# The delta rule's per-head matrices as pairs of 64x64 tiles instead of block-diagonal 128x128

## The chip, the cores and the metric

One core of a Trainium2 chip runs the whole kernel. The metric is the device time in microseconds (us) of one execution, the median of several. Engines: PE is TensorE (matmul), PEld its weight loads, DVE is VectorE, ACT is ScalarE, POOL is GpSimd, SP issues the weight transfers.

## The reference

Two layers over a sequence of T = 256 tokens of width 2048, all in float32. The first layer's mixer is one wide input projection whose columns feed retention heads and 16 RWKV-7 heads of 64 channels. The change touches only the RWKV-7 recurrence:

```python
def step(S, inp):                       # per head, S is 64x64
    r_t, w_t, k_t, v_t, kk_t, a_t = inp
    sa = jnp.einsum('bhvk,bhk->bhv', S, kk_t)
    S = (S * w_t[:, :, None, :]
         - jnp.einsum('bhv,bhk->bhvk', sa, kk_t * a_t)
         + jnp.einsum('bhv,bhk->bhvk', v_t, k_t))
    return S, jnp.einsum('bhvk,bhk->bhv', S, r_t)
```

After it come a head norm, a bonus term, a gate, the output projection and an MLP; the second layer (a gated linear recurrence and an MLP) and a final norm follow.

## The kernel before, in words

The kernel is written for the five engines by hand: each runs its own instruction stream in the order of the code, and semaphores join them. Every float32 weight is split into `w_hi` (ACT, L199) and `w_lo` (DVE, L204), and a "part" (`multiply_part`, L215 to L217) is three wide matmuls of 512 columns on PE. The names below are those of the profile's rows.

The recurrence is computed per block of two heads (128 channels, one head on partitions 0 to 63, the other on 64 to 127), `RW_BLOCKS` = 8 blocks, one after the other, in `rwkv_pe`, `rwkv_act`, `rwkv_dve` and `rwkv_pool`. The 256 tokens are four chunks of 64. Within a block:

1. products: `kappa`, `beta`, `key`, `rho` (the vectors of the recurrence, scaled by the decays) are multiplied with each other per chunk, which gives the 64x64 token-by-token matrices `A`, `seen_v`, `seen_y`. `v`, `key` and `beta` are also transposed into token order (`v_tok`, `key_tok`, `beta_tok`).
2. levels: the inverse of the triangular matrix `I + A` is built by doubling. Each of the levels 1 to 5 is: PE multiplies `level_a` (A masked to the level, by POOL at L856) with the inverse (`y`), DVE subtracts the result from the identity (`beta_bd`, L903), PE multiplies again twice (the inverse and its transpose; level 5 only once), ACT copies one result out (`inv_t`, L980) and DVE the other (`key_bd`, L924).
3. chunks: for each chunk in turn, a right-hand side (`rhs_u`), the solution `u` (`u_bd`), the new state (`state`, DVE L938/L940) and the output. The state goes from chunk to chunk.

Two 64x64 matrices, one per head, are held as one 128x128 tile with zeros off the diagonal (`v_bd`, `beta_bd`, `key_bd`, ... of shape 128 x 4 chunks x 128), so that one 128x128 float32 matmul (`mm`, L768, which the profile shows as two PE passes) does both heads. Zeros are written once, at the start.

While the short chain of a block runs, PE also computes the retention part of the input projection: `more(pe, p, parts, m)` (L1021) puts `m` of the block's 32 wide parts between two steps of the recurrence. The splits of the weights (`split_hi`, `split_lo`) are spread over the ACT and DVE code of the same block in the same way. Norm, gate and bonus of the block before (`pe_mean`, `pe_variance`, `dve_affine`, ...) and the vectors of the block behind (`pe_front_lora`, `pe_front_sum`, `dve_front_kk`, `dve_front_keys`, ...) fill the rest.

Of the kernel before, what the change touches and what calls it, by code (L numbers as in the profile page):

```python
# [11 lines left out]
P = 128  # L12
# [34 lines left out]
CIDENT, CONES, CLEVEL, CSTRICT, CINCL, CSEG = 0, 128, 256, 256 + 128 * LEVELS, 384 + 128 * LEVELS, 448 + 128 * LEVELS  # L47
# [4 lines left out]
def trunk(nc, x_in, params, consts, cossin, rdecay, ev_w_in, ev_w_out, rw_w2, rw_a2, rw_g2, od_w_in, gx_w, ga_w,  # L52
          od_w_out, ff_w1, ff_w2, final_norm, out):
    ctx = ExitStack()
    with ctx:
# [39 lines left out]
        low, shared_end = lasting.at, lasting.at + 94592  # L95
# [27 lines left out]
        def diagonal(name):  # L123
            return rw(name, [P, NCHUNK, P])

        v_bd, beta_bd, key_bd = (diagonal(n) for n in ("v_bd", "beta_bd", "key_bd"))
        seen = rw("seen", [P, NCHUNK, P + CHUNK])
        kappa_bd, rho_in = seen[:, :, 0:P], seen[:, :, P:P + CHUNK]
        v_tok, key_tok, beta_tok = (diagonal(n) for n in ("v_tok", "key_tok", "beta_tok"))
        level_a, inv_t, seen_v = (diagonal(n) for n in ("level_a", "inv_t", "seen_v"))  # L130
        seen_y = rw("seen_y", [P, 2, NCHUNK, CHUNK])
        state = rw("state", [P, 2, P])
        scaled, rhs_u, u_bd = (rw(n, [P, P]) for n in ("scaled", "rhs_u", "u_bd"))
# [25 lines left out]
        tp_seen = tp_pair[1][:, :, 0:2 * (P + CHUNK)].rearrange("p b (c n) -> p b c n", c=2)  # L159
# [470 lines left out]
        def rwkv_zero(dve):  # L630

            for t in (v_bd, beta_bd, key_bd, kappa_bd):
                dve.memset(t[:, :, :], 0.0).then_inc(sem("rw_zeroed"), 1)
# [33 lines left out]
        def rwkv_prepare_act(act):  # L667

            once(act, "rw_zeroed", 11)
# [9 lines left out]
        def dve_front_mix(dve, q):  # L679

            if not isinstance(q, int) or q:
                dve.wait_ge(sem("kappa_ready"), 7 * q)
                dve.wait_ge(sem("bonus_in"), q)
# [36 lines left out]
        def dve_front_keys(dve, q):  # L720

            dve.wait_ge(sem("decay_ready"), 2 * q + 2)
            for a, b in HEADS:
                dve.tensor_tensor(beta_bd[a, :, b], chunks(b_t[a]), chunks(em_t[a]), ALU.mult).then_inc(sem("kappa_ready"), 1)
            for a, b in HEADS:
                dve.tensor_tensor(key_bd[a, :, b], chunks(km_t[a]), chunks(em_t[a]), ALU.mult).then_inc(sem("kappa_ready"), 1)
# [3 lines left out]
        def dve_front_kappa(dve, q):  # L730

            for a, b in HEADS:
                dve.tensor_tensor(kappa_bd[a, :, b], chunks(kk_t[a]), decay[a, :, 0:CHUNK], ALU.mult).then_inc(sem("kappa_ready"), 1)
# [134 lines left out]
        def rwkv_dve(dve, p, norm, front):  # L868
# [9 lines left out]
            if front:  # L878
                dve_front_mix(dve, q)
# [981 lines left out]
```

## Time and profile before

| | before |
|---|---|
| median of 3 runs | 2441.64 us (2440.25 to 2447.41) |
| the profiled execution | 2441.53 us |
| its span | 2439.8 us |
| PE busy | 2389.9 us, 98% |
| DVE busy | 1525.0 us, 63% |
| ACT busy | 1126.0 us, 46% |
| POOL busy | 254.9 us, 10% |
| granted PE clock | 9 of 10 tenths or more in all 40 slices |

The profile names an instruction by its line, the engine, and output <- inputs. Ends of matmuls are modelled: two matmuls in a row overlap in it, so the cost of one in a stream is read from start to start. A float32 matmul is two rows or a "x2"; here one such half is called a pass. `xT_both`, `w_hi` and `w_lo` in a row mean a wide matmul of the projection; `tp_pair` and `acc_pair` are the two halves of PSUM. An operand of the rw region may be named by the tensor that it is a view of (`seen` holds kappa and rho, `con` the constant masks and the identity, `stg`, `extra` and `junk` the vectors).

### The profile page before, as it was taken

The numbers are of one execution on the slowest core, as the hardware profiler recorded it, in microseconds if no ns is written. First come the engines' busy times: TensorE is split into PE (matmuls) and PEld (weight loads), VectorE is DVE, ScalarE is ACT, GpSimd is POOL, SyncE is SP. The second block draws the span as 40 slices with busy tenths as digits, with TensorE's granted clock in tenths as the row PEclk, the third lists the DMA queues.
The fourth block names the chain that finished last, engine by engine and source line by source line (L and its number), as shares of the span: only waits on it lengthen the run. The fifth ranks groups of instructions, "written<-read, shape, count | busy, mean of one in ns | idle before, by whom it ended". The sixth has DMA issues, their size and how long they took to land.

```text
span 2439.8 us, 33574 instructions
## 1 busy us (share of the span) xinstructions
PE 2389.9 (98%) x12422; PEld 2045.4 (84%) x12422; DVE 1525.0 (63%) x1697; ACT 1126.0 (46%) x1429; POOL 254.9 (10%) x184
## 2 busy tenths in 40 slices
PE   7999999999999999999999999989999999999998
PEld 6878888888788888888888888878888888888886
DVE  5467777776566557557566566775665664665664
ACT  5454444544454444344444445765443443443443
POOL 0001123342001001001000000230000000000001
PEclk9999999999999999999999999999999999999999
DMA  7652222333565565565556565545665655556654
GB/s 221 189 148 82 87 87 88 88 88 97 171 180 185 200 191 182 198 189 186 194 180 199 187 201 172 179 146 184 181 195 193 184 191 196 183 190 194 189 193 156
DMA packets 215435, 411.33 MB, mean 169 GB/s; under 512 B 13264, under 2 KB 19792, under 8 KB 215184
## 3 DMA queue, kind: packets, MB, share of 16 engines
q1 hardware_dynamic: 213888, 407.07, 53.4%
q0 software_dynamic: 1424, 2.49, 0.3%
q8 instruction: 92, 1.51, 0.3%
q14 instruction: 31, 0.25, 0.0%
HBM read 407.41 MB, written 2.10 MB: 168 GB/s over the span
## 4 chain that ended last, share of the span: by engine, by line
PE 87%; DVE 2%; ACT 2%; issue 1%; POOL 0%; ACTq 0%; DVEq 0%
PE acc_pair L215 16%; PE acc_pair L217 16%; PE acc_pair L216 16%; PE acc_pair L231 10%; PE tp_pair L231 10%; PE tp_pair L768 6%; PE tp_pair L233 5%; PE acc_pair L233 5%; PE acc_pair L768 2%; PE tp_pair L356 1%; PE acc_pair L1570 1%; PE tp_pair L1570 1%; DVE stg L715 1%; ACT w_hi L199 0%; ACT L760 0%
## 5 line engine op out<-in xcount | busy, mean ns | idle before, releaser
L204 DVE TENSOR_TENSOR w_lo<-raw,w_hi 128x1024 fp32r<-128x1024 f32 (+1 forms) x760 | 1029.5, 1360 | 734.0 <-ACT w_hi L199 727.5
L199 ACT ACTIVATE w_hi<-raw 128x1024 fp32r<-128x1024 f32 (+1 forms) x760 | 800.1, 1055 | 907.9 <-PE acc_pair L217 580.0
L231 PE MATMUL acc_pair<-xT_both,w_hi 128*128 128x512 f32 x1024 | 320.7, 394 | 4.6 <-issue 3.2
L231 PE MATMUL tp_pair<-xT_both,w_hi 128*128 128x512 f32 x1024 | 317.2, 391 | 0.0
L215 PE MATMUL acc_pair<-w_hi,xT_both 128*128 128x512 f32 (+1 forms) x736 | 305.2, 415 | 4.3 <-DVE w_lo L204 4.3
L217 PE MATMUL acc_pair<-w_hi,xT_both 128*128 128x512 f32 (+1 forms) x736 | 285.5, 388 | 0.0
L216 PE MATMUL acc_pair<-w_lo,xT_both 128*128 128x512 f32 (+1 forms) x736 | 284.7, 387 | 0.0
L215 PE MATMUL acc_pair<-w_hi,hidA_hi 128*128 128x512 f32 x640 | 252.1, 394 | 6.3 <-DVE hidA_lo L1604 6.3
L216 PE MATMUL acc_pair<-w_lo,hidA_hi 128*128 128x512 f32 x640 | 251.2, 393 | 0.0
L217 PE MATMUL acc_pair<-w_hi,hidA_lo 128*128 128x512 f32 x640 | 250.8, 392 | 0.0
L215 PE MATMUL acc_pair<-w_hi,hidB_hi 128*128 128x512 f32 x640 | 250.6, 392 | 0.0
L217 PE MATMUL acc_pair<-w_hi,hidB_lo 128*128 128x512 f32 x640 | 249.1, 389 | 0.0
L216 PE MATMUL acc_pair<-w_lo,hidB_hi 128*128 128x512 f32 x640 | 249.0, 389 | 0.0
L231 PEld LDWEIGHTS tp_pair<-xT_both,w_hi 128*128 128x128 f32 x1024 | 192.3, 188 | 43.9
L328 POOL TENSOR_TENSOR stg<-stg,rstd_row 128x1024 f32<-128x1024 f32 x32 | 76.8, 2401 | 1339.2 <-DVE stg L411 1339.2
L233 PE MATMUL tp_pair<-xT_both,w_lo 128*128 128x256 f32 x1024 | 206.3, 283 | 0.0
L233 PE MATMUL acc_pair<-xT_both,w_lo 128*128 128x256 f32 x1024 | 204.5, 282 | 0.0
L231 PEld LDWEIGHTS acc_pair<-xT_both,w_hi 128*128 128x128 f32 x1024 | 176.5, 190 | 27.9 <-issue 5.4
L233 PEld LDWEIGHTS acc_pair<-xT_both,w_lo 128*128 128x128 f32 x1024 | 176.0, 190 | 20.0
L217 PEld LDWEIGHTS acc_pair<-w_hi,xT_both 128*128 128x128 f32 x736 | 138.8, 189 | 28.6
L215 PEld LDWEIGHTS acc_pair<-w_hi,xT_both 128*128 128x128 f32 x736 | 139.7, 190 | 26.1 <-DVE xT_both L421 3.8
L233 PEld LDWEIGHTS tp_pair<-xT_both,w_lo 128*128 128x128 f32 x1024 | 158.9, 191 | 0.0
(245 smaller groups left out, 2656.9 us busy)
## 6 DMA issues: line engine op xcount, KB each, us to landing
raw<-in_ff_w SPq DMA_DIRECT2D x512, 512.0 KB, 3.8
raw<-in_ev_w_in SPq DMA_DIRECT2D x112, 512.0 KB, 3.7
raw<-in_od_w_in SPq DMA_DIRECT2D x64, 512.0 KB, 4.5
raw<-in_ev_w_out SPq DMA_DIRECT2D x32, 512.0 KB, 3.7
raw<-in_od_w_out SPq DMA_DIRECT2D x32, 512.0 KB, 3.6
raw<-in_ev_w_in SPq DMA_DIRECT2D x8, 288.0 KB, 5.9
x<-in_x_in SPq DMA_DIRECT2D x4, 512.0 KB, 7.4
gate_w<-in_gx_w SPq DMA_DIRECT2D x8, 256.0 KB, 2.8
```

Of the source, the lines that this page charges most:

```text
L199: act.activation(w_hi[:, j % RING, :, 0:wide], raw[:, j % RING, :, 0:wide], ACT.Copy).then_inc(hi_ready, 1)
L204: dve.tensor_tensor(w_lo[:, j % RING, :, 0:wide], raw[:, j % RING, :, 0:wide], w_hi[:, j % RING, :, 0:wide], ALU.subtract).then_inc(lo_rea ...
L215: nc.tensor.matmul(o, hi[:, tok], wh, start=(kt == 0), stop=False)
L216: nc.tensor.matmul(o, hi[:, tok], wl, start=False, stop=False)
L217: last = nc.tensor.matmul(o, lo[:, tok], wh, start=False, stop=(kt == KT - 1))
L231: nc.tensor.matmul(o[:, :], w_hi[:, j % RING, kt % KU, c * P:(c + 1) * P], both, start=(kt == 0), stop=False)
L233: last = nc.tensor.matmul(o[:, T:2 * T], w_lo[:, j % RING, kt % KU, c * P:(c + 1) * P], xT_both[:, kt, 0, :], start=False, stop=(kt == KT ...
L328: pool.tensor_tensor(by_tile(hid_sum), by_tile(hid_sum), row, ALU.mult).then_inc(scaled_ready, 1)
L356: last = nc.tensor.transpose(tp[2 * b + c // 2][0:s.shape[1], (c % 2) * T + h * P:(c % 2) * T + (h + 1) * P], s, ident)
L715: own(dve.reciprocal(nrm_t, nrm_t))
L768: return nc.tensor.matmul(out, lhsT, rhs, start=first, stop=last)
L1570: last = nc.tensor.matmul(odd_gate_banks(v, n)[i][:, jh * T:(jh + 1) * T], gate_w[:, n % 2, i, ih, jh * P:(jh + 1) * P], conv[:, 2 * n + i ...
```

## The change

Every per-head matrix is held in 64 columns (128 partitions x 4 chunks x 64, head 0 on the upper partitions, head 1 on the lower), without the zeros. A product is now two matmuls, each of 64 partitions into 64 partitions, one for each head:

```diff
+        def mm_heads(out, lhsT, rhs, first=True, last=True):
+
+            for h in (slice(0, CHUNK), slice(CHUNK, P)):
+                done = mm(out[h], lhsT[h], rhs[h], first, last)
+            return done
```

The products take beta (and key) against kappa and rho together, and the transposes become multiplications by an identity of 64 columns (`eye`):

```diff
-                last = nc.tensor.transpose(tp[0][:, c * P:(c + 1) * P], v_bd[:, c, :], ident)
+                last = mm_heads(in_chunks(tp[3][:, :])[:, c, :], beta_in[:, c, :], seen[:, c, :, :].rearrange("p a n -> p (a n)"))
...
-                mm(tp[1][:, c * P:(c + 1) * P], kappa_bd[:, c, :], beta_bd[:, c, :])
-                mm(acc[1][:, c * CHUNK:(c + 1) * CHUNK], beta_bd[:, c, :], rho_in[:, c, :])
-                last = mm(tp_seen[:, c // 2, c % 2, :], key_bd[:, c, :], seen[:, c, :])
...
+                last = mm_heads(in_chunks(tp[2][:, :])[:, c, :], key_in[:, c, :], seen[:, c, :, :].rearrange("p a n -> p (a n)"))
+            last.then_inc(sem("products_done"), 1)
+            pe.wait_ge(sem("v_ready"), p + 1)
+            for c in range(NCHUNK):
+                last = mm_heads(chunks(tp[0][:, 0:T])[:, c, :], v_in[:, c, :], eye)
...
+            for i, t in enumerate((key_in, beta_in)):
+                for c in range(NCHUNK):
+                    last = mm_heads(chunks(tp[1][:, i * T:(i + 1) * T])[:, c, :], t[:, c, :], eye)
```

The levels and the chunks keep their products, each `mm` turned into `mm_heads`; the wide parts between them move a little (3 between `y` and the next product, none between two levels). POOL masks all five levels at once, early, before its own rotation steps instead of between them:

```diff
             for l in range(1, LEVELS):
-                more(pe, p, parts, 1)
                 pe.wait_ge(sem("level_ready"), 5 * p + l)
-                pe.wait_ge(sem("inv_t_ready"), LEVELS * p + l)
+                pe.wait_ge(sem("inv_ready"), LEVELS * p + l)
                 for c in range(NCHUNK):
-                    last = mm(tp[2][:, c * P:(c + 1) * P], level_a[:, c, :], inv_t[:, c, :])
+                    last = mm_heads(chunks(tp[2][:, 0:T])[:, c, :], level_a[:, l, c, :], inv[:, c, :])
                 last.then_inc(sem("y_done"), 1)
-                more(pe, p, parts, 2)
+                more(pe, p, parts, 3)
...
+            pool.wait_ge(sem("a_ready"), p + 1)
             for l in range(1, LEVELS):
...
+                pool.tensor_tensor(level_a[:, l, :, :], a_t, over_chunks(CLEVEL + l * CHUNK, CHUNK), ALU.mult)\
                     .then_inc(sem("level_ready"), 1)
```

The copies of ACT and DVE shrink with the matrices (256 columns instead of 512 for four chunks, 64 instead of 128 for one), and the two halves of a head-wise DVE or ACT operation become one. ACT's square for the block behind moves from ahead of the levels to behind the copy of level 1:

```diff
-                act.activation(rhs_u[:, :], tp[2][:, 0:P], ACT.Copy).then_inc(sem("rhs_ready"), 1)
+                act.activation(rhs_u[:, :], tp[2][:, 0:CHUNK], ACT.Copy).then_inc(sem("rhs_ready"), 1)
...
-            for a, b in HEADS:
-                dve.tensor_tensor(beta_bd[a, :, b], chunks(b_t[a]), chunks(em_t[a]), ALU.mult).then_inc(sem("kappa_ready"), 1)
+            dve.tensor_tensor(beta_in[:, :, :], chunks(b_t), chunks(em_t), ALU.mult).then_inc(sem("kappa_ready"), 1)
...
                 if l == 1:
                     split_hi(act, g, 4)
                     if front:
+                        act_front_square(act, q)
                         act_front_tanh(act, q)
```

PE's loop over the blocks 1 to 6 is written out (the other engines keep theirs), and the four memsets of the diagonal tiles at the start are gone:

```diff
-                with eng.Fori(1, LAST) as p:
+                for p in range(1, LAST):
                     rwkv_pe(eng, p, True, True, [0, 0])
```

How this stands in PE's stream. Before, in a block of the loop, from `y` of level 1 to `y` of level 2 (`beta_bd` is the identity less `y` here, `key_bd` the inverse; two rows of the same product stand for its four chunks):

```order
L768 MATMUL tp_pair<-inv_t,level_a 128x128 [waits inv_t_ready]
L768 MATMUL tp_pair<-inv_t,level_a 128x128 x3
...
L217 MATMUL acc_pair<-w_hi,xT_both 128x512
L768 MATMUL tp_pair<-beta_bd,key_bd 128x128 [waits w_ready]
L768 MATMUL tp_pair<-beta_bd,key_bd 128x128 x3
L768 MATMUL tp_pair<-key_bd,beta_bd 128x128 x4
L215 MATMUL acc_pair<-w_hi,xT_both 128x512
L216 MATMUL acc_pair<-w_lo,xT_both 128x512
L217 MATMUL acc_pair<-w_hi,xT_both 128x512
```

After, PE at the same place (`w_inv` is the identity less `y`, `inv` and `inv_t` the inverse and its transpose):

```order
L773 MATMUL tp_pair<-inv,level_a 64x64 [waits inv_ready,level_ready,seen_ready]
L773 MATMUL tp_pair<-inv,level_a 64x64 x7
...
L228 MATMUL acc_pair<-w_hi,xT_both 128x512
L773 MATMUL tp_pair<-w_inv,inv_t 64x64 [waits w_ready]
L773 MATMUL tp_pair<-w_inv,inv_t 64x64 x7
L773 MATMUL tp_pair<-inv_t,w_inv 64x64 x8
L773 MATMUL tp_pair<-inv,level_a 64x64 [waits inv_ready,level_ready]
L773 MATMUL tp_pair<-inv,level_a 64x64 x7
```

Four matmuls of 128x128 have become eight of 64x64 each time, and the wide part that stood between the last product of a level and the first of the next is gone from there: `y` of level 2 now waits for ACT's copy (`inv_ready`) with only the second product in between.

The same engine in the chunk loop, from the second chunk's `u` to the third chunk's right-hand side, before:

```order
L768 MATMUL tp_pair<-rhs_u,inv_t 128x128 [waits rhs_ready]
...
L768 MATMUL tp_pair<-v_tok,key_tok 128x128 [waits u_ready]
L768 MATMUL tp_pair<-u_bd,beta_tok 128x128
L768 MATMUL tp_pair<-seen,state 128x64
L768 MATMUL tp_pair<-seen_y,v_tok 128x64
L768 MATMUL tp_pair<-seen_y,u_bd 128x64
L768 MATMUL tp_pair<-state,seen 128x128 [waits state_ready]
L768 MATMUL tp_pair<-v_tok,seen_v 128x128
```

and after (`tokens` holds key and beta in token order, `by_key` and `by_beta` the masked products, `u_neg` is minus u):

```order
L773 MATMUL tp_pair<-rhs_u,inv_t 64x64 [waits rhs_ready]
L773 MATMUL tp_pair<-rhs_u,inv_t 64x64
...
L773 MATMUL tp_pair<-v_tok,tokens 64x64 [waits u_ready]
L773 MATMUL tp_pair<-v_tok,tokens 64x64
L773 MATMUL tp_pair<-u_neg,tokens 64x64 x2
L773 MATMUL tp_pair<-seen,state 64x64 x2
L773 MATMUL tp_pair<-by_key,v_tok 64x64 x2
L773 MATMUL tp_pair<-by_beta,u_neg 64x64 x2
L773 MATMUL tp_pair<-state,seen 64x64 [waits state_ready]
```

The order of the steps is the same, and so are the waits for ACT (`rhs_ready`, `u_ready`) and DVE (`state_ready`); each product is now a pair.

## Rows read from the trace of the kernel before

**Rows 1.** The page: busy time by engine, the busy tenths and granted clock in 40 slices.

```profile
PE 2389.9 (98%) x12422; PEld 2045.4 (84%) x12422; DVE 1525.0 (63%) x1697; ACT 1126.0 (46%) x1429; POOL 254.9 (10%) x184
PEclk9999999999999999999999999999999999999999
```

**Rows 2.** One tile's instructions: `v_tok`, copied once in each block (first and last start).

```profile
L965 ACT ACTIVATE v_tok<-tp_pair x8: 594/595/597, 180.9 to 532.8; 128x512 f32<-128x512 f32 x8
```

**Rows 3.** Busy time by stretch, two blocks: PE, PEld, DVE, ACT, POOL, clock, DMA, GB/s.

```profile
331.50:381.80 50.30, 49.81 (x322) 44.41 (x321) 37.61 (x66) 23.50 (x43) 9.25 (x10) 1.00 0.31 92
432.00:482.40 50.40, 49.91 (x322) 44.50 (x321) 39.95 (x65) 23.61 (x43) 20.59 (x21) 1.00 0.30 86
```

**Rows 4.** Timeline, PE, level 1 of a block: start, us, line, tiles [idle before].

```profile
343.86 0.39 PE L217 MATMUL acc_pair<-w_hi,xT_both 128*128 128x512 f32 x1
344.09 1.05 PE L768 MATMUL tp_pair<-beta_bd,key_bd 128*128 128x128 f32 x8
344.98 1.06 PE L768 MATMUL tp_pair<-key_bd,beta_bd 128*128 128x128 f32 x8
345.79 0.48 PE L215 MATMUL acc_pair<-w_hi,xT_both 128*128 128x512 f32 x1
```

**Rows 5.** Timeline, PE, from one block into the next.

```profile
379.00 0.39 PE L217 MATMUL acc_pair<-w_hi,xT_both 128*128 128x512 f32 x1
379.24 0.60 PE L1031 MATMUL tp_pair<-con,v_bd 128*128 128x128 f32 x4
379.67 0.60 PE L768 MATMUL acc_pair<-stg,con 128*128 128x256 f32 x2
380.11 0.38 PE L768 MATMUL tp_pair<-beta_bd,seen 128*128 128x128 f32 x2
380.33 0.33 PE L768 MATMUL acc_pair<-seen,beta_bd 128*128 128x64 f32 x2
380.50 0.54 PE L768 MATMUL tp_pair<-seen,key_bd 128*128 128x192 f32 x2
380.88 0.38 PE L768 MATMUL tp_pair<-beta_bd,seen 128*128 128x128 f32 x2
```

**Rows 6.** Timeline, PE, the chunk loop: second and third chunk.

```profile
369.34 0.49 PE L768 MATMUL tp_pair<-rhs_u,inv_t 128*128 128x128 f32 x2 [0.22 <-ACT rhs_u L999]
...
370.36 0.38 PE L768 MATMUL tp_pair<-v_tok,key_tok 128*128 128x128 f32 x2
...
371.42 0.48 PE L768 MATMUL tp_pair<-state,seen 128*128 128x128 f32 x2
...
375.02 0.49 PE L768 MATMUL tp_pair<-state,seen 128*128 128x128 f32 x2 [0.22 <-DVE state L940]
```

**Rows 7.** Groups by line and form, one block (331.5 to 381.8): count, busy, mean ns.

```profile
L215 PE MATMUL acc_pair<-w_hi,xT_both 128*128 128x512 f32 x32 | 14.9, 465 | 0.0
L768 PE MATMUL tp_pair<-inv_t,level_a 128*128 128x128 f32 x40 | 5.3, 275 | 0.0
```

**Rows 8.** Timeline, DVE, the chunk loop.

```profile
371.01 0.35 DVE L940 SCALAR_TENSOR_TENSOR state<-tp_pair,decay_end,scaled 128x128 f32<-128x128 f32 x1 [1.67 <-PE tp_pair L768]
371.71 1.75 DVE L715 RECIPROCAL stg<-stg 128x256 f32<-128x256 f32 x1
374.61 0.35 DVE L940 SCALAR_TENSOR_TENSOR state<-tp_pair,decay_end,scaled 128x128 f32<-128x128 f32 x1
```

**Rows 9.** Timeline, ACT, level 1 and level 2, and the first two chunks.

```profile
345.18 0.60 ACT L980 ACTIVATE inv_t<-tp_pair 128x512 f32<-128x512 f32 x1 [3.81 <-PE tp_pair L768]
...
349.92 0.60 ACT L980 ACTIVATE inv_t<-tp_pair 128x512 f32<-128x512 f32 x1 [1.05 <-PE tp_pair L768]
...
366.17 0.28 ACT L1001 ACTIVATE u_bd<-tp_pair 128x128 f32<-128x128 f32 x1 [0.81 <-PE tp_pair L768]
...
369.03 0.26 ACT L999 ACTIVATE rhs_u<-tp_pair 128x128 f32<-128x128 f32 x1
...
377.99 0.38 ACT L1013 ACTIVATE stg<-tp_pair 128x256 f32<-128x256 f32 x1 [1.04 <-PE tp_pair L768]
```

More of the change, by code:

```diff
@@ L1041, in rwkv_pe @@
+            last.then_inc(sem("tokens_done"), 1)
             pe.wait_ge(stg_written, 2 * (RET_STG + p))
             more(pe, p, parts, 3)
[L1043 to L1046 removed]
             if norm:
                 pe_variance(pe, p - 1)
[L1049 to L1050 removed]
@@ L1051, in rwkv_pe @@
[L1051 to L1058 removed]
+            pe.wait_ge(sem("inv_start"), p + 1)
@@ L1059, in rwkv_pe @@
+            pe.wait_ge(sem("tokens_ready"), 2 * p + 2)
+            for c in range(NCHUNK):
+                last = mm_heads(chunks(tp[1][:, 0:T])[:, c, :], inv_t[:, c, :], eye)
+            last.then_inc(sem("inv_done"), 1)
+            more(pe, p, parts, 2)
             if front:
                 pe_front_lora(pe, p + 1)
-            pe.wait_ge(sem("tokens_ready"), 3 * p + 2)
+            pe.wait_ge(sem("seen_ready"), p + 1)
             for l in range(1, LEVELS):
-                more(pe, p, parts, 1)
@@ L1070, in rwkv_pe @@
+                if l == 4 and front:
+                    pe_front_sum(pe, p + 1)
                 pe.wait_ge(sem("w_ready"), 5 * p + l)
                 if l > 1:
-                    pe.wait_ge(sem("inv_ready"), 4 * p + l - 1)
+                    pe.wait_ge(sem("inv_t_ready"), 4 * p + l - 1)
                 for c in range(NCHUNK):
-                    last = mm(tp[1][:, c * P:(c + 1) * P], key_bd[:, c, :], beta_bd[:, c, :])
-                last.then_inc(sem("inv_t_done"), 1)
+                    to = chunks(tp[1][:, 0:T])[:, c, :]
+                    if l < LEVELS - 1:
+                        last = mm_heads(to, inv_t[:, c, :], w_inv[:, c, :])
+                    else:
+                        last = mm_heads(to, w_inv[:, c, :], inv_t[:, c, :])
@@ L1076, in rwkv_pe @@
+                last.then_inc(sem("inv_done"), 1)
                 if l < LEVELS - 1:
                     for c in range(NCHUNK):
-                        last = mm(tp[0][:, c * P:(c + 1) * P], beta_bd[:, c, :], key_bd[:, c, :])
-                    last.then_inc(sem("inv_done"), 1)
-                if l == 3 and front:
-                    pe_front_sum(pe, p + 1)
-            pe.wait_ge(sem("tokens_ready"), 3 * p + 3)
+                        last = mm_heads(chunks(tp[0][:, 0:T])[:, c, :], w_inv[:, c, :], inv_t[:, c, :])
+                    last.then_inc(sem("inv_t_done"), 1)
@@ L1086, in rwkv_pe @@
                     pe.wait_ge(sem("state_ready"), 3 * p + c)
-                    mm(tp[2][:, 0:P], kappa_bd[:, c, :], s, last=False)
-                mm(tp[2][:, 0:P], seen_v[:, c, :], v, first=(c == 0)).then_inc(sem("rhs_done"), 1)
+                    mm_heads(tp[2][:, 0:CHUNK], kappa_in[:, c, :], s, last=False)
+                mm_heads(tp[2][:, 0:CHUNK], seen_v[:, c, :], v, first=(c == 0)).then_inc(sem("rhs_done"), 1)
+                more(pe, p, parts, 1)
                 if c == 0:
```

186 lines of the change are left out of this document (81 added, 105 removed).

## Prediction

> **What bounds the kernel now.** I read the page first: PE is busy 98% of the span, the others 63% and less, and the granted clock stands at the full level in every slice [rows 1]. So time can only be won where PE's own work shrinks. Next I placed the change. `v_tok` is written once per block, eight times from 180.9 to 532.8 us, so a block takes (532.8 - 180.9) / 7 = 50.3 us and the stage that the change touches is 8 x 50.3 = 402 us, a sixth of the span [rows 2]. The view by stretches shows one block from inside: PE 49.8 of 50.3 us, DVE 37.6 (39.9 in the blocks where POOL also rotates), ACT 23.5, DMA a third busy [rows 3]. The reader is to see that PE bounds this stage too, and that DVE is next, with 12 us of slack per block.
>
> **What PE does in a block.** Ends of matmuls are modelled, so I price by starts. A wide matmul follows the one before by 0.23 us (343.86 to 344.09), and four 128x128 products, eight passes, take 344.09 to 344.98 and 344.98 to 345.79, 0.85 us on average with the step to the wide work and 0.89 among themselves, which is 0.11 us a pass [rows 4]. Four transposes take 0.43 us, again 0.11 each; a product of 256 columns 0.44 for two passes; one chunk's three products 0.77 us [rows 5]. Five products of the chunk loop, two of 128 columns and three of 64, take 370.36 to 371.42, 1.06 us, or 0.21 each [rows 6]: a 64-column product costs as much as one of 128. So a pass costs 0.11 us whether it streams 128 columns or 64; under 128 columns something other than streaming sets the pace. The sum for one block:
>
> - 96 wide matmuls (32 each of L215 to L217 [rows 7]) x 0.23 = 22.1
> - 8 products of 256 columns (norm, LoRA, bonus), 16 passes, 3.4 to 3.5
> - 16 transposes x 0.11 = 1.8
> - products, 4 x 0.77 = 3.1
> - levels: 14 groups of four products, 112 passes x 0.11 = 12.4
> - chunk loop: 28 products, 56 passes x 0.11 = 6.2
>
> 49.1 us, and with some 1.3 us of waits it is the 50.3 measured. The last four lines, 23.5 us, are what the change rewrites.
>
> **What replaces it.** Counted in pairs (one `mm_heads`, two matmuls, four passes of 64 columns): 16 pairs for the transposes, 56 in the levels, 28 in the chunk loop, 100 together, and 8 pairs of 128 columns for the products. No row has a tile of 64x64, so the price of a pair is the unknown on which all hangs. Below: the two heads work at once in different corners of the array and a pass of 64 columns by 64 weights costs half of 0.11; a pair then costs 2 x 0.055 = 0.11 us. Middle: half-price passes but one after the other, 4 x 0.055 = 0.22, exactly what the 128x128 product costs now. Above: every pass costs 0.11 however small, as the 64-column ones do now [rows 6], 0.43 a pair. I take 0.11: the two matmuls of a pair share no partition of input or output and no semaphore stands between them. The step from a pass of 0.11 to 0.055 is the weaker half of this choice, since the rows show no pass under 0.11, but those passes all load 128 columns of weights, and the tiles load 64.
>
> The Trainium skill, "TensorE: Matmul & The Clock Gate" (LDWEIGHTS), says that a weight load's time follows its columns, columns / 1.2 GHz, which is 107 ns for 128 and 53 for 64. The flat 0.11 us of [rows 6] agrees with it for 128 columns. It also says that a load overlaps a running matmul of another tile only if the row group differs, which the two heads' do. If the loads themselves still take turns, the sum is that of the middle price.
>
> At 0.11 the rewritten work is 100 x 0.11 + 8 x 0.22 = 12.9 us where it was 23.5: PE loses 10.6 us per block.
>
> **What comes back.** (1) Waits in the chunk loop. From `kappa` of the third chunk to that of the fourth PE takes 371.42 to 375.02, 3.6 us, and ends in a wait for DVE [rows 6]; DVE goes from one `state` to the next through a reciprocal of 1.75 us and two more steps, 371.01 to 374.61, 3.6 us too, and this chain hardly shrinks (to about 3.4) [rows 8]. Likewise the second `rhs_u` stands on ACT 2.9 us behind `u_bd` (a weight split, a table load, a root), 366.17 to 369.03, and PE waits for it already, 0.22 us [rows 9, 6]. PE's own work in each of these two laps falls by 0.9, so what it saves there it mostly waits: I count the loop at 11.7 us against 13.4, which gives 1.4 us back. (2) `y` of the next level now follows at once: ACT starts its copy 0.2 us behind the product's last pass (344.98 to 345.18) and 256 columns take 0.38 us, against 0.45 of PE work in between: 0.2 us with the hand-over, at 4 places, 0.8 us [rows 4, 9]. (3) Going over from 128x128 to tiles and back. The new order has 16 runs of tiles in a block (products and transposes 1, inverse 1, levels 6, chunk loop 8), so 32 changes. Below, nothing: rows show no gap between shapes of full size. Above: a pass is 0.275 us long end to end [rows 7], so a full drain costs at most 0.28 each, 9.0 us, of which some 1.5 lies in front of waits that are there anyway. I take 0.11, one pass's pace not hidden: 3.5 us, less 0.6 for such places, 2.9 us.
>
> The Trainium skill, "TensorEngine Tiling (Array Packing)" (Key Properties), says that a change of tiling mode drains TensorE, while different tiles load and multiply in parallel. No row here shows either. With the drain at its full 0.28 the block would gain 10.6 - 2.2 - 7.5 = 0.9 us, and the sum would be 2434 us.
>
> **What costs nothing.** POOL's masks now all run behind `a_ready`; the other transposes, five wide parts and the norm products of PE lie between that and the first `y`, and five masks of half the size fit into these. ACT's square goes behind level 1's copy and adds 0.5 us there: ACT had 1.05 us of idle time ahead of level 2's copy [rows 9], and PE's shorter level (4.1 instead of 4.75 us) eats most of that; if it is gone, level 2 waits some 0.2 us once a block. DVE's and ACT's copies of four chunks go from 512 to 256 columns (ACT 0.60 to 0.38 us [rows 9]); since both have slack, that is cover only. In blocks 4 to 7 POOL's 12 rotation steps now stand in one row and slow DVE's splits there; DVE's slack of 10 us and more per block [rows 3] covers that. PE's written-out loop: the turn of the loop shows no gap (379.00 to 379.24 is a usual step [rows 5]), so nothing is won; more code to fetch, on a DMA that is a third busy, and nothing lost.
>
> **Sum.** 10.6 - 1.4 - 0.8 - 2.9 = 5.5 us per block, 44 us for eight. The profiled execution took 2441.5 us, which is the median of the runs (2441.6). 2441.5 - 44 = 2397.5, say 2398.
>
> **The rivals.**
> - *The tiles don't overlap* (the change doesn't do what it says): a pair costs 0.22. The products then cost 8 x 0.44 = 3.5, the transposes 3.5, levels and chunks what they cost now: +2.1 us, and 3.3 for the changes of shape, 5.4 a block, +43: 2485 us. For it: a transpose of one pass becomes a pair of four, and no row shows two matmuls at once. Against it: disjoint halves. It decides from about 0.165 us a pair, where the gain is nil.
> - *Each pass has a floor of 0.11 us*, that of issuing or loading whatever the width: 0.43 a pair, 108 x 0.43 = 46.4 against 23.5, and 3.5 more: +26.4 us a block, 2653 us. For it: 64 columns cost as much as 128 [rows 6]. Against it: these all have the weights of 128 columns, which would explain them alone.
> - *Tiles overlap, but changes of shape or half overlap eat it*: 0.28 a change, or a pair near 0.16: 2425 to 2450 us.
>
> **How the numbers follow.** 0.50 for the forecast (own range 2374, with free changes of shape, to 2434, with full drains), 0.25 for no overlap, 0.08 for the floor, 0.17 for the half-eaten gain. A measurement of this kernel tells about 0.3% (7 us) from no change. Faster: 0.50 and 0.10 of the third rival, 0.60. Same: 0.05. Slower: 0.25 + 0.08 + 0.02, 0.35. The range leaves out the floor and the outermost tails: 2374 to 2492.
>
> **What would show it.** The start of one pair to the start of the next inside a level: 0.11, 0.22 or 0.43 us. The four `w_inv` products, now 0.89 us, at 0.45. The step between the last tile and the first wide matmul against the 0.23 of two wide ones, for the change of shape. Waits for `state` and `rhs_u` of about 1 us each in the chunk loop, and 0.2 ahead of each `y`. A block of 44.8 us. The forecast is wrong if a pair costs over 0.165 us, or if PE waits more than 6 us a block.

## The result, and the profile after

The changed kernel takes 2434.41 us (2431.68 to 2435.77, 8 runs) where the kernel before takes 2441.39 us (2438.98 to 2447.41) on the same chip: a ratio of 0.9971, 95% interval 0.9962 to 0.9980. It is faster by 7 us; the forecast was 44. The profiled executions differ by 9.6 us (2441.5 and 2431.9).

The page of the kernel after, against [rows 1], and one tile's instructions, against [rows 2]:

```profile
PE 2362.7 (97%) x14214; PEld 1976.4 (81%) x14214; DVE 1475.5 (61%) x1645; ACT 1098.6 (45%) x1405; POOL 237.5 (10%) x184
L968 ACT ACTIVATE v_tok<-tp_pair x8: 384/385/385, 183.2 to 516.4; 128x256 f32<-128x256 f32 x8
```

PE still bounds the kernel and is 27 us less busy. A block now takes (516.4 - 183.2) / 7 = 47.6 us instead of 50.3, so the stage gains, but 2.7 us a block and not 5.5. To see where in the program the time was won and lost, take three tiles as marks: the first matmul on `hidB_hi` starts the output projection behind the RWKV stage, the first on `gate_w` the second layer's gate, and the last on `hidA_hi` stands at the end of the second MLP. Start of the first and of the last matmul on each, PE, before and then after:

```profile
L215 PE MATMUL acc_pair<-w_hi,hidB_hi x640: 389/389/582, 581.1 to 2427.2; 128*128 128x512 f32 x160
L1570 PE MATMUL tp_pair<-conv,gate_w x64: 377/379/379, 1482.0 to 1574.0; 128*128 128x256 f32 x64
L215 PE MATMUL acc_pair<-w_hi,hidA_hi x640: 389/389/775, 615.0 to 2416.3; 128*128 128x512 f32 x160
```

```profile
L226 PE MATMUL acc_pair<-w_hi,hidB_hi x640: 388/390/587, 560.9 to 2417.0; 128*128 128x512 f32 x160
L1569 PE MATMUL tp_pair<-conv,gate_w x64: 377/380/380, 1460.3 to 1552.3; 128*128 128x256 f32 x64
L226 PE MATMUL acc_pair<-w_hi,hidA_hi x640: 388/390/775, 594.6 to 2406.1; 128*128 128x512 f32 x160
```

At the end of the RWKV stage the new kernel is 20.2 us ahead (581.1 to 560.9), at the start of the second layer's gate 21.7 us (1482.0 to 1460.3), at the end of the second MLP only 10.2 us (2416.3 to 2406.1). So there are two losses against the forecast: 24 us inside the stage (20.2 won instead of 44), and 11.5 us (21.7 - 10.2) far behind it, in the second layer.

**Inside a block.** Timeline, PE, level 1 of the same block, against [rows 4]:

```profile
332.50 0.39 PE L228 MATMUL acc_pair<-w_hi,xT_both 128*128 128x512 f32 x1
332.82 0.68 PE L773 MATMUL tp_pair<-w_inv,inv_t 64*64 64x64 f32 x16
333.34 0.63 PE L773 MATMUL tp_pair<-inv_t,w_inv 64*64 64x64 f32 x16
334.08 0.68 PE L773 MATMUL tp_pair<-inv,level_a 64*64 64x64 f32 x16
334.69 0.50 PE L226 MATMUL acc_pair<-w_hi,xT_both 128*128 128x512 f32 x1
```

And one lap of the chunk loop, against [rows 6]:

```profile
357.30 0.33 PE L773 MATMUL tp_pair<-state,seen 64*64 64x64 f32 x4
...
358.24 0.40 PE L228 MATMUL acc_pair<-w_hi,xT_both 128*128 128x512 f32 x1
358.57 0.33 PE L773 MATMUL tp_pair<-rhs_u,inv_t 64*64 64x64 f32 x4
358.83 0.50 PE L226 MATMUL acc_pair<-w_hi,xT_both 128*128 128x512 f32 x1
359.17 0.39 PE L227 MATMUL acc_pair<-w_lo,xT_both 128*128 128x512 f32 x1
...
359.89 0.28 PE L773 MATMUL tp_pair<-u_neg,tokens 64*64 64x64 f32 x4
360.01 0.28 PE L773 MATMUL tp_pair<-seen,state 64*64 64x64 f32 x4
360.12 0.28 PE L773 MATMUL tp_pair<-by_key,v_tok 64*64 64x64 f32 x4
360.24 0.28 PE L773 MATMUL tp_pair<-by_beta,u_neg 64*64 64x64 f32 x4
360.90 0.33 PE L773 MATMUL tp_pair<-state,seen 64*64 64x64 f32 x4 [0.37 <-DVE state L944]
```

Read starts, not durations. Pairs in a row (359.89, 360.01, 360.12, 360.24) are 0.115 us apart: the two heads' matmuls do overlap, as forecast. But a single pair between two wide parts, 358.24 to 359.17, takes 0.93 us, where wide + pair + wide at their own pace would take 0.23 + 0.115 + 0.23 = 0.575: entering and leaving the tile shape costs 0.355 us a run (0.10 ahead of the tiles, 0.145 behind them, 0.11 behind the first wide matmul). The forecast had 0.22, and thought a sixth of it hidden (0.6 of 3.5). In the level, `y` starts 0.74 us behind the product ahead of it instead of 0.46, since it waits for ACT's copy: 0.28 us, four times a block.

The block rebuilt from these rows: 22.1 (wide) + 3.4 (256 columns) + 100 x 0.115 + 8 x 0.23 = 13.3 (tiles) + 16 x 0.355 = 5.7 (shape) + 4 x 0.28 = 1.1 (`y`) + some 1.5 (waits in the chunk loop; the steps over the pace in the rows of this block come to 1.4) = 47.1 us. The blocks 1 to 3 measure 47.2.

**In the later blocks.** Blocks 4 to 6 take 48.9 us. Busy time by stretch, one of each kind, against [rows 3]; PE's longest wait in the second; and the DVE work that ends just ahead of it, beside POOL's. The three operations of L698 and those of L638 are the mix (`dve_front_mix`):

```profile
321.30:368.90 47.60, 46.50 (x556) 35.53 (x552) 31.41 (x59) 20.60 (x40) 7.70 (x10) 1.00 0.34 98
416.50:464.10 47.60, 44.88 (x539) 34.26 (x536) 34.69 (x59) 19.59 (x39) 18.25 (x21) 1.00 0.32 93
430.61 0.68 PE L773 MATMUL tp_pair<-w_inv,inv_t 64*64 64x64 f32 x16 [1.61 <-DVE w_inv L905]
```

```profile
425.84 0.88 DVE L638 TENSOR_TENSOR stg<-z 128x255 f32 x1
427.59 2.63 DVE L698 SCALAR_TENSOR_TENSOR z<-stg,par,z 128x256 f32 x3
430.15 0.41 DVE L905 TENSOR_TENSOR w_inv<-con,tp_pair 128x256 f32<-128x256 f32 x1
425.53 1.78 POOL L1256 TENSOR_TENSOR z<-ret_tok,z 128x256 f32<-128x256 f32 x2
427.28 3.52 POOL L1256 TENSOR_TENSOR ret_tok<-ret_tok,z 128x256 f32<-128x256 f32 x4
```

In block 3, where POOL has no tensor work beside them, the same two DVE lines take 0.41 (329.73) and 1.26 us (330.52). DVE is 34.7 of 47.6 us busy, so it has slack over the block, and yet PE waits 1.6 us, because the slack doesn't lie ahead of this `w_inv`.

A part of the change that neither its description nor the forecast names bears on this. In the kernel before, the mix stood at the head of DVE's block, ahead of the masks of the products, where POOL did nothing beside it; the change moved it to directly ahead of the first `w_inv`. DVE, before:

```profile
435.44 1.27 DVE L689 SCALAR_TENSOR_TENSOR z<-stg,par,z 128x256 f32 x3
436.63 0.42 DVE L884 TENSOR_TENSOR seen_v<-tp_pair,con 128x256 f32<-128x256 f32 x1
```

Block 0 shows the new place without POOL's rotation. There DVE has a weight split and the mix between the masks and `w_inv`, and PE has its longest wait of the stage:

```profile
190.26 0.88 PE L773 MATMUL tp_pair<-w_inv,inv_t 64*64 64x64 f32 x16 [3.04 <-DVE w_inv L905]
```

Behind it the granted clock is at its lower level (1.2 instead of 2.4 GHz) for a while: 0.67 on the mean from 192 to 195 us, where the kernel before has 1.00 (190 to 195). No run below takes this wait away.

**In the second MLP.** PE runs a loop of its own there (L242 is in it). The page's line for it, before and after, and the first instruction behind a turn of that loop, with the stretch around it (after):

```profile
L231 PE MATMUL acc_pair<-xT_both,w_hi 128*128 128x512 f32 x1024 | 320.7, 394 | 4.6 <-issue 3.2
```

```profile
L242 PE MATMUL acc_pair<-xT_both,w_hi 128*128 128x512 f32 x1024 | 322.8, 397 | 12.1 <-issue 12.1
1922.91 1.22 PE L242 MATMUL acc_pair<-xT_both,w_hi 128*128 128x512 f32 x2 [4.97 <-issue]
1923.93 1.06 PE L242 MATMUL tp_pair<-xT_both,w_hi 128*128 128x512 f32 x2
1924.79 1.05 PE L242 MATMUL acc_pair<-xT_both,w_hi 128*128 128x512 f32 x2
1917.00:1931.00 14.00, 9.03 (x41) 7.72 (x41) 6.76 (x6) 3.09 (x4) 2.34 (x1) 0.76 0.34 103
```

PE stands still for 4.97 us at 1917.9 and 5.08 us at 2101.9, waiting for nothing that the profile shows, and behind it the granted clock is at its lower level for a while: 0.76 in that stretch, and 0.86 us between matmul pairs that take 0.46 at the full one. The change touched nothing in this loop. What else differs is that PE's block loop is written out and the program longer. Length alone is not all of it: the first MLP is built by the same lines, and its two turns cost 0.81 and 1.20 us before and 1.00 and 1.03 after.

### The profile page after: what moved, and what is told of

It reads as the page before. It is cut to its first block, busy times and chain, and to the rows that moved or that the text cites. A ratio compares the mean times of both kernels' runs of the same rounds, so it can differ in the third digit from the quotient of the medians.

```text
span 2430.2 us, 36910 instructions
## 1 busy us (share of the span) xinstructions
PE 2362.7 (97%) x14214; PEld 1976.4 (81%) x14214; DVE 1475.5 (61%) x1645; ACT 1098.6 (45%) x1405; POOL 237.5 (10%) x184
## 4 chain that ended last, share of the span: by engine, by line
PE 92%; DVE 3%; issue 2%; ACT 2%; POOL 0%; DMA 0%; DVEq 0%; SPq 0%; ACTq 0%
PE acc_pair L226 19%; PE acc_pair L227 18%; PE acc_pair L228 18%; PE acc_pair L242 10%; PE tp_pair L242 10%; PE tp_pair L244 5%; PE acc_pair L244 5%; PE tp_pair L773 5%; PE acc_pair L773 1%; PE tp_pair L367 1%; DVE stg L724 1%; PE acc_pair L1569 1%; PE tp_pair L1569 1%; DVE w_lo L215 0%; ACT L766 0%
## 5 line engine op out<-in xcount | busy, mean ns | idle before, releaser
L215 DVE TENSOR_TENSOR w_lo<-raw,w_hi 128x1024 fp32r<-128x1024 f32 (+1 forms) x760 | 1014.8, 1339 | 764.3 <-ACT w_hi L210 758.0
L242 PE MATMUL acc_pair<-xT_both,w_hi 128*128 128x512 f32 x1024 | 322.8, 397 | 12.1 <-issue 12.1
L242 PE MATMUL tp_pair<-xT_both,w_hi 128*128 128x512 f32 x1024 | 319.4, 393 | 0.0
L242 PEld LDWEIGHTS tp_pair<-xT_both,w_hi 128*128 128x128 f32 x1024 | 193.5, 189 | 44.0
L242 PEld LDWEIGHTS acc_pair<-xT_both,w_hi 128*128 128x128 f32 x1024 | 177.9, 191 | 35.4 <-issue 12.9
```

The costliest lines, as they stand in the source:

```text
L215: dve.tensor_tensor(w_lo[:, j % RING, :, 0:wide], raw[:, j % RING, :, 0:wide], w_hi[:, j % RING, :, 0:wide], ALU.subtract).then_inc(lo_rea ...
L242: nc.tensor.matmul(o[:, :], w_hi[:, j % RING, kt % KU, c * P:(c + 1) * P], both, start=(kt == 0), stop=False)
```

## The experiments

All ratios are to the kernel before, on the same chip, with 95% intervals.

### PE's block loop written out, alone

```diff
-                with eng.Fori(1, LAST) as p:
+                for p in range(1, LAST):
                     rwkv_pe(eng, p, True, True, [0, 0])
```

> The kernel before with one edit: PE's loop over the blocks 1 to 6 of the recurrence is written out, as in the changed kernel; no tiles of 64x64. Theory A (the stalls of 5 us at the two turns of the second MLP's loop, seen in the changed kernel, come from the longer code of PE): the same stalls appear here, the time is 8 to 12 us above the kernel before (about 2451 us), and the blocks still take 50.3 us each. Theory B (the stalls come with the tiles or with the changed timing of transfers): no stall above 1.5 us, and the time is that of the kernel before within 3 us.

Measured on the kernel before with this edit alone: 2451.67 us (2449.89 to 2451.91), ratio 1.0043 (1.0029 to 1.0056): 10.7 us over the 2441.01 of the kernel before on that chip. Its blocks take what they took; the rows behind the turns of the second MLP's loop changed:

```profile
1940.19 0.72 PE L231 MATMUL acc_pair<-xT_both,w_hi 128*128 128x512 f32 x2 [1.19 <-issue]
1944.36 0.59 PE L231 MATMUL tp_pair<-xT_both,w_hi 128*128 128x512 f32 x1 [3.22 <-issue]
1938.00:1950.00 12.00, 7.60 (x32) 6.26 (x31) 5.73 (x5) 3.09 (x4) 2.34 (x1) 0.72 0.38 118
```

A standstill at each turn again, here in two pieces (1.10 and 2.92 us at the other turn), and the same fall of the clock. From the start of the gate (1481.3) to the last matmul on `hidA_hi` (2424.5) this kernel takes 8.9 us more than the one before; the changed kernel takes 11.5 more. So at least 8.9 of the 11.5 us do not come from the tiles, but from the line on which the forecast said "nothing lost".

### PE's MLP loop written out too

```diff
-            with eng.Fori(0, QUARTERS - 1) as q:
+            def turn(q):
...
+            if role == "pe":
+                for q in range(QUARTERS - 1):
+                    turn(q)
+            else:
+                with eng.Fori(0, QUARTERS - 1) as q:
+                    turn(q)
```

`turn(q)` holds the loop's body as it was.

> The changed kernel with one edit: PE's loop over the quarters of both MLPs is written out too (three turns each), so that PE has no loop turns there. Theory A (PE waits for its instructions where a loop turns back): the four waits by issue (1.0, 1.0, 5.0, 5.1 us) vanish, with the slow clock behind the long ones, and the time falls by 12 to 16 us to about 2420 us. Theory B (PE waits for code whether it jumps or not, since there is more of it): the waits move to other places and the time stays within 4 us of 2434 us.

> The kernel before with PE's loop over the quarters of both MLPs written out, nothing else. Theory A (loop turns cost PE what the trace shows there): four waits of 0.8 to 1.5 us vanish, the time falls by 3 to 5 us to about 2437 us; the tiles' own gain is then the distance from this kernel to the changed one with the same edit, some 17 to 20 us. Theory B: no change within 2 us.

On the changed kernel: 2415.95 us (2413.72 to 2416.99), ratio 0.9896 (0.9881 to 0.9911). On the kernel before (block loop kept): 2435.09 us (2434.39 to 2435.85), ratio 0.9976 (0.9967 to 0.9986). Without turns no wait by issue is left, and the clock holds:

```profile
1917.00:1929.00 12.00, 12.00 (x71) 10.57 (x70) 10.46 (x8) 6.57 (x8) 2.40 (x1) 1.00 0.59 173
```

The written-out loop gives 5.9 us to the kernel before (2441.01 on that chip) and some 18 to the one after: the turns cost about 12 us more in the latter, the 11.5 seen above. Both gains are a little over what was expected (3 to 5, and 12 to 16). Freed of the turns, the change is worth 2435.1 - 2416.0 = 19.1 us, within the 17 to 20 expected. That is what the tiles bring together with the new order of the work around them, and what follows is measured against these 2416 us.

### The two heads one after the other

```diff
-                for c in range(NCHUNK):
-                    last = mm_heads(chunks(tp[2][:, 0:T])[:, c, :], level_a[:, l, c, :], inv[:, c, :])
+                for h in (slice(0, CHUNK), slice(CHUNK, P)):
+                    for c in range(NCHUNK):
+                        last = mm(chunks(tp[2][:, 0:T])[h, c, :], level_a[h, l, c, :], inv[h, c, :])
```

The same in the other groups of the levels; the rest is the changed kernel.

> The changed kernel with the order inside each group of the levels turned: the four chunks of head 0, then the four of head 1, instead of the two heads in turn; the same 64x64 matmuls in the same groups. Theory A (a pair costs 0.115 us because two neighbours in the stream, one of each head, run at once): a group of eight 64x64 matmuls takes about 0.9 us instead of 0.46, the 14 groups of a block 6 us more, the block 53.5 instead of 47.6 us and the kernel about 2482 us. Theory B (no overlap, each pass simply costs 0.029 us whatever its neighbour): a group still takes 0.46 us and the time is that of the changed kernel, about 2434 us.

Measured: 2454.59 us (2451.88 to 2455.74), ratio 1.0055 (1.0039 to 1.0070), 20 us slower than the changed kernel.

```profile
341.29 0.79 PE L773 MATMUL tp_pair<-w_inv,inv_t 64*64 64x64 f32 x13
341.87 0.27 PE L773 MATMUL tp_pair<-inv_t,w_inv 64*64 64x64 f32 x1
341.92 0.22 PE L773 MATMUL tp_pair<-w_inv,inv_t 64*64 64x64 f32 x1
...
342.82 0.93 PE L773 MATMUL tp_pair<-inv,level_a 64*64 64x64 f32 x16
343.68 0.50 PE L226 MATMUL acc_pair<-w_hi,xT_both 128*128 128x512 f32 x1
```

Sixteen passes and the way out of them take 0.86 us (342.82 to 343.68) instead of 0.61. So part of the pace is the overlap of the two heads, and in these rows it comes only between neighbours in the stream: the rows of two products interleave (341.87, 341.92) only where the last passes of one meet the first of the next, in the other head. But apart, a pass takes 0.045 us (thirteen from 341.29 to 341.87, 0.58 us), well under 0.11: a small tile is cheap by itself, and a pair is 0.18 us without overlap, not the 0.22 behind the 48 us that were expected. At 0.18 the 14 groups would still cost 3.6 us more a block, 29 in all; the blocks 1 to 3 grew by 2.6 (47.2 to 49.8), since two products interleave at their seam and the longer product covers half of the wait of `y`. That makes the 20 us.

### One more run of tiles per level

```diff
                 for c in range(NCHUNK):
+                    if c == 2:
+                        more(pe, p, parts, 1)
                     last = mm_heads(chunks(tp[2][:, 0:T])[:, c, :], level_a[:, l, c, :], inv[:, c, :])
                 last.then_inc(sem("y_done"), 1)
-                more(pe, p, parts, 3)
+                more(pe, p, parts, 2)
```

> Base: the changed kernel with PE's MLP loops written out (2415.95 us). Edit: in each of the five levels the group y is cut in two halves of two chunks, and one of the three wide parts behind it is put between them. The same matmuls, but PE goes to tiles and back five times more per block. Theory A (going into tiles and back costs PE about 0.34 us together, 0.17 each way): 5 x 0.34 = 1.7 us a block, 13.6 us in all, about 2430 us. Theory B (a change of shape is free and the gaps seen are the waits for ACT and DVE): the same time as the base within 3 us. With the full pipeline drained each way, 0.55 us together, it would be 2438 us.

> The control for the run with y in halves: the kernel before with PE's MLP loops written out (2435.1 us), and the same cut of y in two halves with a wide part between them, all at 128x128, so no change of tile shape. Theory A and B both expect the same time within 2 us; if it rises by several us, the cut itself costs something (y_done comes 0.7 us later) and has to be taken off the other run.

On the changed kernel with the MLP loop written out: 2426.43 us (2426.16 to 2428.22), ratio 0.9941 (0.9928 to 0.9955), 10.5 us more for the same work (13.6 were expected). The blocks 1 to 3 go from 47.19 to 49.05 us, 1.86 for five more runs: 0.37 a run, against the 0.355 read from single rows. In full-size shapes the same cut gave 2450.75 us (2450.21 to 2452.11), 15.7 more; that is no clean control, since only one wide part was left behind `y` and PE then waits for DVE:

```profile
349.71 0.40 PE L217 MATMUL acc_pair<-w_hi,xT_both 128*128 128x512 f32 x1
350.28 1.16 PE L775 MATMUL tp_pair<-beta_bd,key_bd 128*128 128x128 f32 x8 [0.18 <-DVE beta_bd L910]
```

0.57 us where 0.23 is the pace. The cut by itself costs nothing there: from the first half of `y` through the wide part to the second half takes 1.13 us (347.67 to 348.80), four passes at 0.11 and three wide matmuls at 0.23. The tile kernel, with two parts behind its `y`, shows no wait at this place (338.11 to 338.43, the 0.32 of any change of shape), so its price is the shape's: full-size shapes pay for the cut only through that wait.

### Where the waits in the block sit

Four edits, each on top of the MLP loop written out. First DVE's `dve_front_kk` (the reciprocal chain) from between the second and third `state` to behind the last:

```diff
-                if c == 1 and front:
-                    dve_front_kk(dve, front_own, q)
             if front:
+                dve_front_kk(dve, front_own, q)
                 dve_front_keys(dve, q)
```

> Base as before (changed kernel, PE's MLP loops written out, 2415.95 us). Edit: DVE's reciprocal and two more steps for the block behind (dve_front_kk) stand behind the state of the third chunk instead of ahead of it. Theory A (PE waits 0.3 to 0.5 us per block for DVE's chain from the second state to the third, which the change left at 3.6 us): that wait goes, PE's lap from the third kappa to the fourth falls from 3.6 to about 3.1 us, seven blocks, 3 to 4 us, about 2412 us. Theory B (the lap is bound by PE's own work and changes of shape): no change, or slower by what kappa_ready of the next block comes later.

Measured 2412.59 us (2411.51 to 2414.36), ratio 0.9882 (0.9867 to 0.9897): 3.4 better, which is no more than the interval is wide; the trace decides. The lap that the forecast priced at 3.6 us (356.77 to 360.37 without this edit) is now 3.26, 0.34 less in each of seven blocks, 2.4 of the 3.4 us:

```profile
356.81 0.33 PE L780 MATMUL tp_pair<-state,seen 64*64 64x64 f32 x4
360.07 0.33 PE L780 MATMUL tp_pair<-state,seen 64*64 64x64 f32 x4
```

Then (without that edit) a wide part back ahead of `y` in the levels 2 to 5, to cover ACT's copy:

```diff
             for l in range(1, LEVELS):
+                if l > 1:
+                    more(pe, p, parts, 1)
...
-                more(pe, p, parts, 3)
+                more(pe, p, parts, 3 if l == 1 else 2)
```

> Base as before (2415.95 us). Edit: one of the three wide parts of levels 2 to 5 goes back to where the kernel before had it, ahead of y. It hides ACT's copy of the inverse (0.28 us of waiting at each of four places) and costs one more run of tiles each (0.34 us by theory A). Theory A: 4 x (0.34 - 0.28) x 8 = +2 us, no gain from hiding the wait. Theory B (changes of shape are free): 4 x 0.28 x 8 = 9 us faster.

Measured 2416.39 us (2415.63 to 2420.17), ratio 0.9904 (0.9889 to 0.9919): no difference. The cover saves 0.28 us of waiting and costs one more run of tiles, 0.36; that is the same within the noise.

On `kk_later`, ACT's root to the second chunk and its copy of `v` to the first:

```diff
                     if front:
-                        act_front_root(act, q)
+                        act_front_v(act, q)
                 if c == 1 and front:
-                    act_front_v(act, q)
+                    act_front_root(act, q)
```

> Base: the run with DVE's steps later (2412.6 us). Edit: ACT's root with its table load goes from the first to the second chunk, and the copy of v from the second to the first. Theory A (PE's lap from the first to the second u waits for ACT: rhs_u starts 2.8 us behind u_neg, PE 0.2 to 0.3 us late): that wait goes, 0.2 us x 7, 1 to 2 us faster, about 2411 us. Theory B (the lap is PE's own work): same time.

Measured 2412.65 us (2412.43 to 2413.38), ratio 0.9883 (0.9866 to 0.9899): the wait for the second `rhs_u` is gone from the trace and a block is 46.7 instead of 46.87 us, which is too little for the median.

And on `kk_later`, the wide part between the right-hand side and `u` of the chunks 3 and 4 taken to behind `u`, which makes two runs of tiles fewer:

```diff
-                more(pe, p, parts, 1)
+                if c < 2:
+                    more(pe, p, parts, 1)
...
-                more(pe, p, parts, 1)
+                more(pe, p, parts, 1 if c < 2 else 2)
```

> Base: the run with DVE's steps later (2412.6 us). Edit: in chunks 2 and 3 the wide part between the right-hand side and u goes behind u, so that PE stays in tiles and each block has 14 runs of tiles instead of 16. Theory A (a run costs 0.32 us, and ACT's copy without cover about 0.5 us): 2 x (0.5 - 0.32) x 8 = 3 us slower, about 2415.5 us. Theory B (the changes of shape are what the chunk loop is bound by, and a run costs more than the hand-over): faster.

Measured 2416.44 us (2415.70 to 2417.58), ratio 0.9897 (0.9880 to 0.9913): 3.8 worse, and a block goes from 46.87 to 47.27 us, 3.2 us for eight. The run saved (0.36) is less than the wait for ACT that it had covered: `rhs_u` starts 0.61 us behind the pair ahead of it, where the pace is 0.115, so this hand-over costs 0.5 us.

```profile
358.02 0.28 PE L780 MATMUL tp_pair<-v_tok,by_key 64*64 64x64 f32 x4
358.63 0.33 PE L780 MATMUL tp_pair<-rhs_u,inv_t 64*64 64x64 f32 x4 [0.33 <-ACT rhs_u L1005]
```

### POOL's rotation moved off DVE's mix

On `root_later`: POOL waits for the first `y` ahead of its twelve steps, or before each three of them for the next `y`.

```diff
             if turns is not None:
+                pool.wait_ge(sem("y_done"), 5 * p + 1)
                 for i in range(12):
                     rotate_step(pool, turns + i // 6, i % 6)
```

```diff
                 for i in range(12):
+                    if i % 3 == 0:
+                        pool.wait_ge(sem("y_done"), 5 * p + i // 3 + 1)
                     rotate_step(pool, turns + i // 6, i % 6)
```

> Question: blocks 4 to 7 take 48.4 us each here and blocks 1 to 3 take 46.7; the one place where they differ in PE's chain of waits is the first w_inv of a block, for which PE waits 1.6 us in blocks 4 to 6, while POOL's twelve rotation steps (1.78 + 3.52 + 2.29 + 3.97 us) run beside DVE's mix (mix differences .88 instead of .41, the three mixes 2.63 instead of 1.26). Edit on the kernel root_later: POOL waits for the first y of the block before the twelve steps, so that they run behind the first w_inv. Theory A (POOL's steps slow exactly the DVE work ahead of that w_inv, and DVE has slack behind it): the 1.6 us wait goes, blocks 4 to 6 take 46.7 us, and the time falls by 4 x 1.65 = 6.6 us, to 2406 (2404 to 2408). Theory B (the steps slow DVE's work wherever they run, and the wait comes back at the w_inv or inv_t of a later level): under 2 us, 2411 to 2414.

> The same kernel root_later, but POOL's steps are spread as in the kernel before the change: three behind each of the first four y of the block, instead of twelve in a row. Theory A: as turns_later, the first w_inv is free and the time is 2406 (2404 to 2408); the spread adds nothing. Theory B (it is twelve in a row that matters, and a wait comes back in turns_later at a later level): this one alone reaches 2406, and turns_later stays at 2411 or more. Theory C (the last three steps now end some 3 us later, behind the fourth y, and hold back the loads of the next block's low-rank matrices that POOL issues behind them): a new wait of PE for lora_w, and a time over turns_later by 1 us or more.

Measured 2406.49 us (2405.30 to 2407.68), ratio 0.9862 (0.9846 to 0.9879), and 2406.46 us (2405.45 to 2407.14), ratio 0.9859 (0.9843 to 0.9876). Both are the best versions, 28 us under the changed kernel and 34 to 35 under the one before. `turns_later`, DVE, POOL and PE in block 5:

```profile
422.21 2.23 DVE L705 SCALAR_TENSOR_TENSOR z<-stg,par,z 128x256 f32 x3
424.37 0.41 DVE L913 TENSOR_TENSOR w_inv<-con,tp_pair 128x256 f32<-128x256 f32 x1
422.40 1.76 POOL L1263 TENSOR_TENSOR z<-ret_tok,z 128x256 f32<-128x256 f32 x2 [1.25 <-PE tp_pair L780]
424.83 0.68 PE L780 MATMUL tp_pair<-w_inv,inv_t 64*64 64x64 f32 x16 [0.25 <-DVE w_inv L913]
```

The wait falls from 1.61 to 0.25 us, and a block from 48.37 to 47.02. What is left is the part of the mix that POOL still runs beside (2.23 us instead of 1.26). No wait came back at a later level, and twelve steps in a row or three at a time make no difference. The expected size per block was about right, but not the count: block 7 has no mix and had no such wait, so it is three blocks x 1.35 = 4.1 us. The median fell by 6.2 us, but from one chip to another, whose kernels before differ by 0.8; the rest, 1.3 us, is not shown to come from this edit, and in the trace of `turns_later` 1.5 us lie ahead of the first block. The mix was not put back at the head of the block, so how much of the wait its new place would cost without POOL's steps beside it is shown only by block 3 (no wait) and block 0 (3.04 us).

## Why the prediction was wrong, step by step

The forecast was 2398 us; measured were 2434.4, just outside the likeliest case's own range (it ended at 2434) and inside the range given. The working gave 44 us, of which 7 arrived.

1. **What bounds it; the count of PE's work.** Right. PE was the bound, and a price per start rebuilt both blocks to 0.2 us, with waits of 1.3 us in one and 1.5 in the other that are in part what the sum left over. Two small slips change nothing: 100 x 0.11 + 8 x 0.22 is 12.8 and not 12.9, and by the forecast's own terms the gain is nil from a pair of 0.157 us and not 0.165.
2. **A pair at 0.11.** Right: 0.115, with the rivals 0.22 and 0.43 refuted, though the closeness is partly luck. The reason had two halves, a pass at 0.055 and two heads wholly at once. Apart, a pass takes 0.045 us, less than that; and the overlap is worth a factor of 1.6 (0.18 to 0.115) and not 2. The two misses nearly cancel. The Trainium skill, "TensorE: Matmul & The Clock Gate" (LDWEIGHTS), puts a weight load at its columns / 1.2 GHz, an estimate of 53 ns for 64 columns, and the same page lets loads overlap between row groups. With the heads in turn each head's pass has 0.058 us, just above that estimate; with the heads apart it takes 0.045, below it, and there the measurement decides.
3. **Changes of shape, 2.9 us a block.** The step that failed inside the stage: 16 runs x 0.355 = 5.7 us. The size was put at one pass's pace for each change, 0.11, and is 0.18; and the 0.6 us of hidden ones are not to be seen, as the waits of 1.3 us of the block before were used up instead. The Trainium skill, "TensorEngine Tiling (Array Packing)" (Key Properties), says that a change of mode drains TensorE; the trace agrees that there is a price, and puts it at two thirds of a full 0.28. Against the forecast block of 44.8: +2.8 for shape, +0.4 for the pairs (0.115 for 0.11), +0.3 for `y` (1.1 for 0.8), +0.1 for the chunk loop (1.5 for 1.4), less 1.3 of old waits, makes 47.1. Over eight blocks this step and its small companions cost 18 us. The experiment with five more runs in a block bears the price out, 0.37 a run.
4. **Waits for `state`, `rhs_u` and `y`.** Right in kind: 3.60 us from `kappa` to `kappa` as read from DVE's chain, and moving that chain shortened the lap by 0.34 us. The waits of about 1 us each that were named as a sign are not there: the rows show 0.15 to 0.37 us idle, as the changes of shape fill the time that PE had saved in these laps.
5. **"DVE's slack of 10 us and more per block covers" POOL's rotation.** Failed. Slack over a block says nothing about a deadline in it. What POOL slowed was not only the splits that the forecast named but the mix, which the change had moved ahead of the first `w_inv`. PE waited 1.61 us in each of three blocks, 5 us with the hand-over (48.9 against 47.2), and moving the rotation behind the first `y` took all but 0.25 us of the wait away. The Trainium skill, "SBUF — State Buffer" (SBUF: two separate sides), makes a DVE operation with two inputs from SBUF and a GpSimd operation that reads SBUF take turns on one pair of ports. The trace agrees: 0.41 becomes 0.88 us and 1.26 becomes 2.63, and only where POOL runs.
6. **PE's written-out loop, "nothing lost".** Failed, and it is the largest loss after that of step 3: 10.7 us by itself on the kernel before, 11.5 in the changed kernel. The row read for it, the turn of the block loop, showed no gap, rightly. The loss lies at the turns of another loop, 1300 us later, which the page of before already showed with 3.2 us of waits by issue.

44 - 18 (step 3) - 5 (step 5) - 11.5 (step 6) = 9.5 us, against 9.6 between the two profiled executions. That agreement is closer than the terms are: they are rounded, and they take all blocks alike, while block 0 has waits of its own in both kernels (it went from 49.45 to 44.90 us). The third rival, "changes of shape eat it", gave a time that holds the result, but for half of the right reason: without the 11.5 us of the second MLP the kernel would be at 2423.

## What to carry to other kernels

Small tiles that use the array in parallel are worth it in long runs: charge each run of tiles between full-size matmuls 0.36 us, and count the runs before counting the matmuls. Here a pair saves 0.105 us (0.22 to 0.115), so a run pays from four pairs on, and each `rhs_u` pair that stands alone between wide parts loses 0.25. When an edit lengthens one engine's program, look for waits by issue at the turns of all its other loops, not at the place of the edit. Before calling a slowed engine covered by its slack, find the next instruction that someone waits for and look whether the slack lies ahead of it. List every engine's order before and after the change: here the mix changed its place, and nobody had priced it.

## What the runs showed of the hardware

A pair of float32 64x64 products for two heads takes 0.115 us (four passes) and one of 64x128 takes 0.23, if the heads alternate in the stream; with the heads one after the other a group of four pairs and the way out of it takes 0.25 us longer. Entering and leaving the tile shape costs 0.355 us a run. At a loop's turn PE can stand still by issue for 1 to 5 us. How long depends on the program around it: 0.8 to 1.2 us in the kernel before, 1.2 and 3.2 at one turn of the second MLP with its block loop written out, 5.0 in the changed kernel. Behind the longer ones the granted clock was at its lower level, and that is the rest of the loss: in the second MLP the standstills themselves, 4.97 and 5.08 us against 1.48 and 1.17 before the change, explain only 7.4 of the 11.5 us (the profile puts the 1.48 down to DVE, not to issue). The eight rows behind the first of them take 5.2 us (1922.91 to 1928.10), where the same eight at the full clock take 2.8; twice that difference is 4.9 us, enough for the rest. Why the written-out block loop makes the turns of an unchanged loop longer in the second MLP, and not in the first, stays open; the profile shows only the wait. The loop of the changed kernel put back was not tried.
